# RMS norm of the residual after the mixer, taken from three means instead of from the added residual

## What was changed

Y is the mixer's output, r its inverse root. The mean of (x + rY)² is taken as mean(x²) + r(2 mean(xY) + r mean(YY)). ScalarE squares each tile of x and of the gained Y during `out_*`, VectorE multiplies x by Y and sums all four kinds of tile (square of Y without gain, YY, xx, xY), TensorE takes the means after the last product. VectorE then combines them, and the scaling and adding of the tiles moves into the loop that norms them. The reload of the residual is issued ahead of the first slab's low part instead of behind it.

```diff
@@ norm_dve
             if k:
                 rest_dve(dve, use, half, k - 1, lo)
+            if following is not None:
+                following(k)
@@ new functions
+def mean_square_act(act, l, segs):
+    lo = SEGS[segs[0]][0]
+    act.wait_ge(ap_scaled.sem, ap_scaled.ready(2 * l + 1, 0))
+    nc.scalar.activation(SUM_RS[:, lo:T], SUM_RS[:, lo:T], ACT.Ln, bias=one[:, 0:1])
+    act.drain()
+    nc.scalar.activation(SUM_RS[:, lo:T], SUM_RS[:, lo:T], ACT.Exp, scale=-0.5).then_inc(rs_made, 1)
+
+def add_and_norm_dve(dve, l, segs, Y):
+    def add_tile(k):
+        nc.vector.tensor_tensor(NSQ[k % 2][:, lo:T], Y[:, k, lo:T], NRS[:, lo:T], ALU.mult)
+        dve.drain()
+        nc.vector.tensor_tensor(RES[:, k, lo:T], RES[:, k, lo:T], NSQ[k % 2][:, lo:T], ALU.add).then_inc(added.sem, 1)
+        dve.drain()
+    dve.wait_ge(rs_made, 4 * l + 2)
+    ...
+    # out = YY * NRS; out += 2 * XY; out *= NRS; out += XX; out = max(out, 0)
+    ...
+    nc.vector.tensor_scalar(out[:, lo:T], out[:, lo:T], 0.0, 1.0, ALU.max, ALU.mult).then_inc(ap_scaled.sem, 1)
+    add_tile(0)
+    dve.sem_inc(f_mid.sem, 2)
+    def following(k):
+        if k + 1 < KD:
+            add_tile(k + 1)
+    norm_dve(dve, 2 * l + 1, 1, segs, out, following)
@@ out_dve
-for m in range(1, KD - 1):
+for m in range(KD - 1):
     dve.wait_ge(sq_made.sem, sq_made.ready(use, m))
-    last = nc.vector.tensor_tensor(SQ_SUM[:, lo:T], ...)
-    last.then_inc(sq_used.sem, 2 if m == 1 else 1)
+    nc.vector.tensor_tensor(xy if m == 0 else xy_tile, RES[:, m, lo:T], Y[:, m, lo:T], ALU.mult)
+    if m:
+        for total, tile in ((SQ_SUM[:, lo:T], sq_tile), (yy, yy_tile), (xx, xx_tile)):
+            nc.vector.tensor_tensor(total, tile[0] if m == 1 else total, tile[m % 2], ALU.add)
     dve.drain()
+    if m:
+        nc.vector.tensor_tensor(xy, xy, xy_tile, ALU.add)
+        dve.drain().then_inc(sq_used.sem, 2 if m == 1 else 1)
 dve.drain().then_inc(sq_summed.sem, 1)
+dve.wait_ge(sq_made.sem, sq_made.ready(use, KD - 1))
+nc.vector.tensor_tensor(yy_tile[1], Y[:, KD - 1, lo:T], Y[:, KD - 1, lo:T], ALU.mult)
+nc.vector.tensor_tensor(xy_tile, RES[:, KD - 1, lo:T], Y[:, KD - 1, lo:T], ALU.mult)
+dve.drain().then_inc(sq_made.sem, KD)
@@ out_pe
-for source, made in ((SQ_SUM, sq_summed), (NSQ[(KD - 1) % 2], sq_made)):
-    ...
+pe.wait_ge(sq_summed.sem, sq_summed.ready(l, 0))
+mean_pe(segs, SQ_SUM, 6, True, False)
+mean_pe(segs, SUM_YY, YY_PAIR, True, False)
+mean_pe(segs, SUM_XY, XY_PAIR, True, False)
+pe.wait_ge(sq_made.sem, sq_made.ready(use, KD - 1))
+mean_pe(segs, NSQ[(KD - 1) % 2], 6, False, True).then_inc(sq_used.sem, 1)
+mean_pe(segs, SUM_XX, XX_PAIR, True, False)
+mean_pe(segs, XX_TILE[1], XX_PAIR, False, True)
+pe.wait_ge(sq_made.sem, sq_made.ready(use + 1, KD - 1))
+mean_pe(segs, YY_TILE[1], YY_PAIR, False, True).then_inc(sq_used.sem, KD // 4)
+mean_pe(segs, XY_TILE, XY_PAIR, False, True).then_inc(sq_used.sem, 3 * KD // 4)
@@ out_act, behind the eviction and square of tile m - 1
+    if tile == 0:
+        act.wait_ge(resid_back, 16 * (l + 1))
+    if tile < KD - 1:
+        act.drain()
+        nc.scalar.activation(YY_TILE[tile % 2][:, lo:T], Y[:, tile, lo:T], ACT.Square)
+        last = nc.scalar.activation(XX_TILE[tile % 2][:, lo:T], RES[:, tile, lo:T], ACT.Square)
+    last.then_inc(sq_made.sem, 1)
@@ out_pool
+pool.dma_start(resid[:, :], a["resid_dram"] if l else a["x"]).then_inc(resid_back, 16)
 for m in range(KD):
     ...
-    if m == 0:
-        pool.dma_start(resid[:, :], a["resid_dram"] if l else a["x"]).then_inc(resid_back, 16)
@@ order of the calls
-stats_pe(pe, 4 * l + 2, segs_of(l))
-stats_act(act, 4 * l + 2, segs_of(l), 2 * l, lambda u: None)
+mean_square_act(act, l, segs_of(l))
-add_dve(dve, 2 * l, 0, segs_of(l), Y)
-dve.sem_inc(f_mid.sem, 2)
-norm_dve(dve, 2 * l + 1, 1, segs_of(l))
+add_and_norm_dve(dve, l, segs_of(l), Y)
```

More of the change, by code:

```diff
@@ L217, in program @@
         resid_back = sem("residual_loaded_again")
-        ap_scaled = Count(sem("norm_scaled"), KD)
+        ap_scaled = Count(sem("norm_scaled"), KD + 1)
         LOGEXP, SIGMOID, SILU = "natural_log_exp_and_others", "sigmoid_and_others", "silu_and_others"
@@ L545, in rest_dve, with norm_dve @@
             nc.vector.tensor_tensor(rest[:, k, lo:T], WHOLE[half][k % 4][:, lo:T], high[:, k, lo:T], ALU.subtract).then_inc(norm_rest.sem, 1)
-        def norm_dve(dve, use, half, segs):
+        def norm_dve(dve, use, half, segs, rs=NRS, following=None):
             lo = SEGS[segs[0]][0]
@@ L554, in norm_dve @@
                     dve.wait_ge(scaled_used.sem, scaled_used.ready(use, k // 2 - 1 if k % 2 else k - 2))
-                nc.vector.tensor_tensor(NTMP[half][k % 2][:, lo:T], RES[:, k, lo:T], NRS[:, lo:T], ALU.mult).then_inc(ap_scaled.sem, 1)
+                nc.vector.tensor_tensor(NTMP[half][k % 2][:, lo:T], RES[:, k, lo:T], rs[:, lo:T], ALU.mult).then_inc(ap_scaled.sem, 1)
                 if k % 2 == 0:
@@ L569, in norm_act @@
             for k in range(KD):
-                act.wait_ge(ap_scaled.sem, ap_scaled.ready(use, k))
+                act.wait_ge(ap_scaled.sem, ap_scaled.ready(use, k + 1))
                 if k >= 4:
@@ L600, in add_dve, with mean_pe @@
                 dve.drain()
+        SUM_RS = arena[:, (NJ - 1) * T:NJ * T]
+        SUM_XY, SUM_YY, SUM_XX = [arena[:, 2 * WS0 + n * T:2 * WS0 + (n + 1) * T] for n in (1, 2, 3)]
+        XY_TILE = arena[:, 2 * WS0 + 4 * T:2 * WS0 + 5 * T]
+        YY_TILE = [arena[:, NJ * T + n * T:NJ * T + (n + 1) * T] for n in range(2)]
+        XX_TILE = WHOLE[0][0:2]
+        XY_PAIR, YY_PAIR, XX_PAIR = 4, 0, 2
+        def mean_pe(segs, source, bank_pair, start, stop):
+            for s in segs:
+                last = nc.tensor.matmul(pair(bank_pair)[s], MEAN_D, source[:, SEGS[s][0]:SEGS[s][1]], start=start, stop=stop)
+            return last
@@ new lines, in mean_square_act @@
+        def mean_square_act(act, l, segs):
[5 more added lines that the diff above has]
+        def add_and_norm_dve(dve, l, segs, Y):
+            use, lo = 4 * l + 2, SEGS[segs[0]][0]
+            out = SUM_RS
+            def add_tile(k):
[4 more added lines that the diff above has]
+            dve.wait_ge(rs_made, 4 * l + 2)
+            dve.wait_ge(sq_used.sem, sq_used.ready(use, KD // 4 - 1))
+            for s in segs:
+                c0, c1 = SEGS[s]
+                nc.vector.tensor_tensor(out[:, c0:c1], pair(YY_PAIR)[s], NRS[:, c0:c1], ALU.mult)
+            dve.drain()
+            dve.wait_ge(sq_used.sem, sq_used.ready(use, KD // 2 - 1))
+            for s in segs:
+                c0, c1 = SEGS[s]
+                nc.vector.scalar_tensor_tensor(out=out[:, c0:c1], in0=pair(XY_PAIR)[s], scalar=2.0, in1=out[:, c0:c1], op0=ALU.mult, op1=ALU.add)
+            dve.drain()
+            nc.vector.tensor_tensor(out[:, lo:T], out[:, lo:T], NRS[:, lo:T], ALU.mult)
+            dve.drain()
+            dve.wait_ge(sq_used.sem, sq_used.ready(use, KD - 1))
+            for s in segs:
+                c0, c1 = SEGS[s]
+                nc.vector.tensor_tensor(out[:, c0:c1], pair(XX_PAIR)[s], out[:, c0:c1], ALU.add)
+            dve.drain()
+            nc.vector.tensor_scalar(out[:, lo:T], out[:, lo:T], 0.0, 1.0, ALU.max, ALU.mult).then_inc(ap_scaled.sem, 1)
[5 more added lines that the diff above has]
+            norm_dve(dve, 2 * l + 1, 1, segs, out, following)
@@ L2487, in out_dve @@
             use, lo = 4 * l + 1, SEGS[segs_of(l)[0]][0]
-            for m in range(1, KD - 1):
+            xy, yy, xx, xy_tile = [x[:, lo:T] for x in (SUM_XY, SUM_YY, SUM_XX, XY_TILE)]
+            yy_tile, xx_tile, sq_tile = [[x[:, lo:T] for x in tiles] for tiles in (YY_TILE, XX_TILE, NSQ)]
+            for m in range(KD - 1):
                 dve.wait_ge(sq_made.sem, sq_made.ready(use, m))
-                last = nc.vector.tensor_tensor(SQ_SUM[:, lo:T], NSQ[0][:, lo:T] if m == 1 else SQ_SUM[:, lo:T], NSQ[m % 2][:, lo:T], ALU.add)
-                last.then_inc(sq_used.sem, 2 if m == 1 else 1)
+                nc.vector.tensor_tensor(xy if m == 0 else xy_tile, RES[:, m, lo:T], Y[:, m, lo:T], ALU.mult)
+                if m:
+                    for total, tile in ((SQ_SUM[:, lo:T], sq_tile), (yy, yy_tile), (xx, xx_tile)):
+                        nc.vector.tensor_tensor(total, tile[0] if m == 1 else total, tile[m % 2], ALU.add)
                 dve.drain()
+                if m:
+                    nc.vector.tensor_tensor(xy, xy, xy_tile, ALU.add)
+                    dve.drain().then_inc(sq_used.sem, 2 if m == 1 else 1)
             dve.drain().then_inc(sq_summed.sem, 1)
+            dve.wait_ge(sq_made.sem, sq_made.ready(use, KD - 1))
+            nc.vector.tensor_tensor(yy_tile[1], Y[:, KD - 1, lo:T], Y[:, KD - 1, lo:T], ALU.mult)
+            nc.vector.tensor_tensor(xy_tile, RES[:, KD - 1, lo:T], Y[:, KD - 1, lo:T], ALU.mult)
+            dve.drain().then_inc(sq_made.sem, KD)
         def out_pe(pe, l):
@@ L2532, in out_act @@
                 if m == KD:
```

(14 more changed lines are left out.)

## The program it belongs to

```python
def rms_norm(x, g):
    y = x * lax.rsqrt(jnp.mean(x * x, axis=-1, keepdims=True) + EPS)
    return y * g

# token_mixing ends in: y_x = merge_branches(...)   # sum of gated branches @ w_o
x = x + gate1 * rms_norm(y_x, norm_g[l, 1])
hx = rms_norm(x, norm_g[l, 2]) * (1.0 + sc2) + sh2
a, b = jnp.split(hx @ w_in, 2, axis=-1)             # w_ffn_in, feed-forward part
```

## Where the time went without the edit

| | us |
|---|---|
| time, median of 3 runs | 3372.45 (3363.77 to 3373.14) |
| profiled execution, its own time | 3366.48 |
| its span | 3364.7 |
| TensorE busy | 3114.7 (93%) |
| VectorE, ScalarE, GpSimd busy | 1511.8, 1162.6, 833.8 |
| layer 0: last product of `w_o` ends, first of the feed-forward part starts | 1309.45, 1339.49 |
| layer 1: the same | 2956.67, 2980.21 |

### Its profile

How to read it: one execution, slowest core, us unless ns; L and a number is a source line. 1 busy time by engine, 2 the same in 40 slices (tenths; PEclk the granted TensorE clock), 3 DMA queues, 4 the chain that set the end, 5 groups by cost and what they waited for, 6 DMA issues and landing times.

```text
span 3364.7 us, 79208 instructions
## 1 busy us (share of the span) xinstructions
PE 3114.7 (93%) x34382; PEld 2494.2 (74%) x34382; DVE 1511.8 (45%) x2358; ACT 1162.6 (35%) x2403; POOL 833.8 (25%) x518
## 2 busy tenths in 40 slices
PE   7999898999999998999999888989899989989998
PEld 5777676778777786888888666767677767768886
DVE  4455563745454653100144464756565446430033
ACT  4433333423343434211112353433343344342222
POOL 2211111111123222222223221111111233434453
PEclk9999999999999999999999989999999999999999
DMA  5424243434454441111111233424143343522322
GB/s 211 135 98 143 84 136 103 129 122 143 144 172 144 154 172 57 44 62 63 66 52 61 77 97 101 120 69 121 65 122 107 100 132 115 187 69 94 100 87 75
DMA packets 246714, 364.56 MB, mean 108 GB/s; under 512 B 154080, under 2 KB 155376, under 8 KB 245904
## 3 DMA queue, kind: packets, MB, share of 16 engines
q1 hardware_dynamic: 226976, 294.57, 27.8%
q10 hardware_dynamic: 14976, 35.66, 2.7%
q0 software_dynamic: 4464, 29.92, 2.6%
HBM read 290.88 MB, written 69.21 MB: 107 GB/s over the span
## 4 chain that ended last, share of the span: by engine, by line
PE 78%; DVE 6%; ACT 4%; issue 4%; DVEq 2%; DMA 2%; POOLq 1%; PEld 1%; SPq 1%; POOL 0%; PEldq 0%; ACTq 0%
PE banks L281 21%; PE banks L282 18%; PE banks L283 18%; PE banks L1684 2%; PE banks L1023 2%; PE banks L1695 1%; PE banks L1648 1%; PE banks L395 1%; PE banks L1687 1%; PE banks L1745 1%; PE banks L2057 1%; POOLq L2428 1%; DVE arena L597 1%; PE banks L1051 1%; PE banks L2068 1%
## 5 line engine op out<-in xcount | busy, mean ns | idle before, releaser
L283 PE MATMUL banks<-hx_rounded,slot_rounded 128*128 128x512 f32 (+1 forms) x1624 | 577.2, 355 | 0.0
L906 POOL TENSOR_TENSOR slot_rounded<-slot,branch_weights_high 128x512 fp32r<-128x512 f32 x188 | 251.4, 1358 | 1271.2 <-ACT branch_weights_high L901 1269.9
L281 PE MATMUL banks<-hx_high,weight_parts 128*128 128x512 f32 (+1 forms) x1512 | 538.0, 356 | 10.9 <-DVE hx_low L545 10.4
L281 PE MATMUL banks<-hx_rounded,branch_weights_high 128*128 128x512 f32 (+1 forms) x1280 | 498.2, 389 | 44.0 <-DVE arena L1364 8.7
L282 PE MATMUL banks<-hx_low,weight_parts 128*128 128x512 f32 (+1 forms) x1512 | 538.2, 356 | 0.0
L283 PE MATMUL banks<-hx_high,weight_parts 128*128 128x512 f32 (+1 forms) x1512 | 536.5, 355 | 0.0
L282 PE MATMUL banks<-resid_rounded,branch_weights_high 128*128 128x512 f32 (+1 forms) x1280 | 453.8, 355 | 0.0
L283 PEld LDWEIGHTS banks<-hx_rounded,slot_rounded 128*128 128x128 f32 x1624 | 313.0, 193 | 44.2
L281 PEld LDWEIGHTS banks<-hx_rounded,branch_weights_high 128*128 128x128 f32 x1280 | 246.5, 193 | 122.8 <-issue 74.8
L281 PEld LDWEIGHTS banks<-hx_high,weight_parts 128*128 128x128 f32 x1512 | 287.0, 190 | 55.1 <-issue 13.8
L283 PEld LDWEIGHTS banks<-hx_high,weight_parts 128*128 128x128 f32 x1512 | 286.4, 189 | 40.9
(11 more groups left out here) (263 smaller groups left out, 5862.8 us busy)
## 6 DMA issues: line engine op xcount, KB each, us to landing
slot<-in_w_mix SPq DMA_DIRECT2D x120, 512.0 KB, 4.0
slot<-in_w_ffn_in SPq DMA_DIRECT2D x88, 512.0 KB, 3.3
arena<-chunk_inputs SPq DMA_DIRECT2D x48, 640.0 KB, 4.6
arena<-in_w_ada SPq DMA_DIRECT2D x50, 512.0 KB, 5.1
slot<-in_w_ffn_out SPq DMA_DIRECT2D x44, 512.0 KB, 3.2
slot<-in_w_ada SPq DMA_DIRECT2D x40, 512.0 KB, 4.2
chunk_inputs<-arena SPq DMA_DIRECT2D x80, 256.0 KB, 3.9
arena<-side_projections POOLq DMA_DIRECT2D x16, 1152.0 KB, 6.4
```

The costliest lines, as they stand in the source:

```text
L281: first = nc.tensor.matmul(out, w_hi, x_hi, start=start, stop=False)
L283: return first, nc.tensor.matmul(out, w_lo, x_hi, start=False, stop=stop)
L906: last = nc.gpsimd.tensor_tensor(slots_r[g % 3][:, half], slots[g % 3][:, half], weights_high(g)[:, half], ALU.subtract)
```

## A guess before measuring

TensorE was taken to bound the kernel, standing still 30.0 us in layer 0 and 23.5 us in layer 1 at the change. Terms -1 - 1 + 1.7 + 1 gave about +1 us, forecast 3372 us, likely range 3362 to 3382.

## Measured

Slower: a run takes 0.52% more time than it did.

The changed kernel takes 3387.17 us (median of 6 runs, 3384.77 to 3389.78) against 3370.5 us for the kernel before, run on the same chips. The ratio is 1.0052, 95% interval 1.0039 to 1.0065: it is slower by half a per cent, some 17 us.

| from, to (trace, us) | before | after | difference |
|---|---|---|---|
| layer 0, eviction of output product 0 to that of product 7 | 58.38 | 59.04 | +0.7 |
| layer 0, eviction of product 7 to the first SiLU | 59.21 | 63.83 | +4.6 |
| layer 1, eviction of product 0 to that of product 7 | 41.36 | 50.96 | +9.6 |
| layer 1, eviction of product 7 to the first SiLU | 42.97 | 46.70 | +3.7 |

The account below looks back on a forecast made before the run.

Parts of the forecast that it names:

- restart of TensorE: Between output projection and feed-forward part: eight adds leave the chain, so TensorE starts about 6 us (layer 0), 5 us (layer 1) earlier.
- given back by the slower norm loop: Norm loop on VectorE: from about 2.4 to 4.4 us a tile in layer 0; first feed-forward blocks end only about 1 us sooner.
- waits behind the two new squares: Layer 1 output projection: squares delay ScalarE's rounding by 1.3 us; about every second product waits 0.6 us, 1.7 us in all.
- reload of the residual: Layer 1 output projection: GpSimd's wait moves from slab 2 (3.0 us of TensorE) to slab 1 (about 4 us), another 1 us lost.
- -1 - 1: Opening feed-forward blocks: what is left of the earlier restart, about 1 us sooner in either layer.
- TensorE staying at half clock while starved, about 15 us, 3387 us: Strongest way to end slower: TensorE starved of tiles stays at half clock, about 15 us, 3387 us; chance of slower 0.16.

## Looking back

### Why the prediction was wrong

The forecast was no measurable change, 3372 us in a range of 3362 to 3382; measured was 3387 us, slower by 0.52%. **The step that failed is the restart of TensorE: the forecast had it 6 us earlier in layer 0 and 5 us in layer 1 behind the last product of the output projection, and it was 1.7 and 1.6 us, because the operations of VectorE ahead of it were priced without GpSimd beside them.** The sequence of events was foreseen, but every other term of the sum erred in the same direction:

| term of the forecast, us | forecast | measured |
|---|---|---|
| restart of TensorE, layers 0 and 1 | -6, -5 | -1.7, -1.6 |
| given back by the slower norm loop, the same | +5, +4 | +6.3, +5.3 |
| waits behind the two new squares, layer 1 | +1.7 | +3.95 |
| reload of the residual, layer 1 | +1 | +5.6 |
| output projection of layer 0 | 0 | +0.7 |
| sum | about +1 | +18.6 |

The first two rows together are the "-1 - 1" of the forecast's sum. The last column is from the two traces, whose spans differ by 18.3 us; its first two rows end at the first SiLU, ScalarE's first step on the finished opening blocks.

**The main cause of the 17 us: the change makes TensorE wait for tiles of a slower norm loop, for a reload that holds GpSimd, and for VectorE's sums, which GpSimd delays; and by these last waits its gain, the earlier restart, shrinks to 1.7 and 1.6 us.** Each of the three was taken out of the changed kernel alone. Without the scale and add of residual tiles 1 to 7 in the norm loop it took 3373.2 us, 14.0 us less. With the reload issued by ScalarE it took 3379.5 us, 7.7 us less; 3.3 us of such a wait were in the kernel before as well. With GpSimd's four low parts for the opening of the feed-forward part held back behind VectorE's last products it took 3381.1 us, 6.1 us less. These three come to more than 17 us, as the change also gives something. With the last two, and with the two new squares of each tile behind the rounding of the next weight slab, it took 3370.2 us, level with the kernel before (ratio 1.0002, 0.9990 to 1.0014). So the slower loop, which was foreseen, uses up the gain; the reload, VectorE beside GpSimd and the late squares make the loss.

**"TensorE starts again about 6 us earlier in layer 0 and 5 us in layer 1": it was 1.7 and 1.6 us.** The chain behind the last product was priced with VectorE operations of 0.96 and 0.69 us. The last add and the last two products took 2.8 to 3.1 us each in layer 0 and 2.5 to 2.8 us in layer 1, because GpSimd makes four low parts in that stretch, and TensorE stood 4.2 and 4.5 us waiting for sums. With those low parts held back the same operations took 0.95 and 0.96 us in layer 0, and TensorE restarted 3.9 and 2.9 us earlier than in the changed kernel, so 5.6 and 4.5 us earlier than before: the forecast's chain was right but for this price. The kernel before has the same four low parts there, but in layer 0 only one 0.96 us add and then a wait for the means, so that trace hardly showed the price. The sign was in layer 1, in its chain of waits (start us, us, what), and it was passed over:

```profile
2961.59 2.67 DVE arena L597
...
2964.95 0.69 DVE arena L597
```

The first of these multiplications ran beside a low part of GpSimd (2961.15, 2.55 us), the second beside none. The Trainium skill, page "SBUF — State Buffer", section "Who interferes with whom", says that a VectorE instruction with two SBUF inputs contends with a GpSimd instruction that reads SBUF, through a read interface that one of them holds for its whole instruction. By that rule each such operation waits out one of GpSimd's, and the traces agree: 0.69 us became 2.68 us beside a low part of 2.55 us, and in layer 0 GpSimd's own low parts in `w_o` grew from 2.39 to 3.08 us.

**"The wait moves from slab 2 (3.0 us) to slab 1 (about 4 us), another 1 us lost": right sequence, wrong size.** GpSimd issued the reload before slab 0's low part instead of after it, and its low part of slab 1 in layer 1 did not start until the reload had landed. TensorE's wait was 5.9 us, as the transfer took 12.5 us and not 11, and it had a consequence that the sum left out: behind it the granted clock was 0.50, and product 1 took 8.5 us where 5.4 us are usual. After the 3.0 us wait of the kernel before the clock had stayed at 1.00 (TensorE's waits in layer 1, then the windows view):

```profile
PE banks L281 <- POOL weight_parts L2546: 3.0, 1, 3.0
```

```profile
2924.00:2930.00 6.00, 6.00 (x28) 1.00 0.52 175
```

In all the reload cost 8.9 us less the 3.3 us of before, 5.6 us and not 1. That wait follows the issuing engine: with the same 3 MB in flight but issued by ScalarE, slab 1's low part started 0.1 us behind its rounding, 3 us before the transfer landed. The Trainium skill, page "DMA: Bandwidth & Descriptors", section "SWDGE vs HWDGE vs iDMA", says that a transfer issued from GpSimd has its descriptors made in software by GpSimd's own cores, and one issued from ScalarE by hardware. The profile agrees as to the queues: the software queue q0 carried it (144 packets, 3.15 MB), and then the hardware queue q10. Why the low part had to wait for the landing is not shown by any row: the program has a drain of GpSimd between the two low parts, and no run tells that drain from the queue.

**"The pace of the norm loop goes to 4.4 us a tile, and TensorE will wait for tiles": right, and dearer than said.** The pace was 4.43 us. TensorE waited 5.3 us within the opening blocks of layer 0 and 3.1 us in those of layer 1. After a 2.7 us wait in layer 0 its clock fell to half again: from 1352 to 1356 the mean was 0.61. The first blocks ended not 1 us earlier but 4.6 and 3.7 us later than before. Without the adds in the loop these two stretches, from the eviction of the last product to the first SiLU, were 15.0 us shorter, 3.5 us of it by an earlier restart and the rest by the pace. With the other costs gone TensorE did restart 5.6 and 4.5 us earlier than before, and the same stretches were still 0.8 us longer than before in each layer: the loop gave back all of it, and more than the 5 and 4 us of the forecast.

**The rival "TensorE staying at half clock while starved, about 15 us, 3387 us" has the measured time by chance.** In layer 0 the clock was at half a second time, for about 3.4 us; in layer 1 the first stretch at half after the restart lasted some 7 us against 3.9 us before. That is not 15 us: most of the loss lies in the late restart, the waits for tiles and the reload.

**"About every second product waits 0.6 us, 1.7 us in all": measured were 3.95 us.** The two squares ahead of the rounding do delay it. But ahead of slab 4's rounding ScalarE itself waited 1.8 us for VectorE's sums, which ran beside a low part of GpSimd (4.06 us for three adds that take 1.88 us by themselves). With the squares behind the rounding alone 1.9 us of this went in the trace, and the time did not move (3387.2 us): the last sums gave most of it back.

In short, the forecast took durations from a stretch in which VectorE and GpSimd hardly met, and applied them to one in which they meet all the time; and it priced TensorE's wait for the reload at its length, without the clock behind it.

### What to carry to other kernels

When a change gives an engine more work, price its operations from rows in which its neighbours are as busy as they will be, and look for the odd long instance of a short operation in the trace: it can be the contention that the change will make common, as the 2.67 us one was here. Where work leaves a serial chain but goes into the loop that feeds the bottleneck, compare the new pace of that loop with what the bottleneck consumes; an earlier start is worth nothing beyond it. Before a transfer is issued earlier on an engine that also computes, see what stands behind it in that engine's queue.

### What the hardware showed

- A 3 MB transfer issued by GpSimd kept GpSimd's second low part behind it from starting until it landed (9.3 us idle), though the first low part (2.37 us) ran behind the issue. Issued by ScalarE it held neither engine: GpSimd was idle 0.27 us there, and ScalarE's next instruction started 1.1 us behind the issue.
- After a 3.0 us wait TensorE's granted clock stayed at 1.00; after waits of 5.9 us, and of 2.7 us where shorter waits (1.1 and 1.5 us) had gone before, it was at 0.50 to 0.61, and matmuls of 0.39 us took 0.63 us. One wait's length alone doesn't tell it.
- Adds and products from SBUF on VectorE beside subtractions from SBUF on GpSimd took 2.5 to 3.1 us instead of 0.69 to 0.96 us, and GpSimd's 3.08 instead of 2.39 us. With GpSimd silent the same operations took 0.95 and 0.96 us.
